# Value products one step later, top-k rounds spread out, and the negated maximum on ScalarE in a hybrid attention and DeltaNet layer

### What does this kernel compute?

```python
hn = rms_norm(h, ln_w)
proj = hn @ w_in
(aq, ak, av, ag, iq, ik, iw, dq, dk, dv, dz, db, da) = jnp.split(proj, split_points, axis=-1)

# indexer: each query keeps its 128 best causal keys, shared by all heads
score = jnp.einsum("bqhs,bqh->bqs", jax.nn.relu(jnp.einsum("bqhd,bsd->bqhs", qib, k_idx)), wb)
_, idx = lax.top_k(jnp.where(causal, score, NEG), 128)
# attention over the kept keys, in query blocks of 128
logits = q . k_sel * (64 ** -0.5)
p = jax.nn.softmax(logits, axis=-1)
o_a = (p @ v_sel) * jax.nn.silu(ag)

# DeltaNet: causal convolution of width 4 and silu on q, k, v, then the chunked delta rule
q_d, k_d, v_d = split(silu(causal_depthwise_conv(concat[dq, dk, dv], dn_conv_w)))
o_d = rms_norm(chunk_gated_delta_rule(l2(q_d), l2(k_d), v_d, beta, g)) * silu(dz)
h = h + concat[o_a, o_d] @ w_out
```

### What was edited?

The value products of pair p-2 stand ahead of the transpositions of pair p-1, instead of those of pair p-1 behind the logits of pair p. In the last step, which has no new pair, three steps of the DeltaNet (dQ 2, dK 0, dec 0) stand ahead of the value products of the last pair; they stood one unit later. The 48 rounds of the search are dealt out by a table over 18 units, instead of 4 for each of the units of aq (block 1) and av (block 2), 3 for each of dk and 1 for each of dq (block 3), and in av they come behind the pair of the unit. The low parts of the two weights made in the units 2 and 3 of av are made in halves, the second behind the pair. ScalarE multiplies the maximum by the negated scale, where VectorE did it.

```diff
--- before.py
+++ after.py
@@ -128,31 +128,50 @@
             if s[2] == AH - 1:
                 plan.append(("causal", s[1]))
     plan.append(("norm", "ak"))
+
+    search = [("topk", qb, i, 16) for qb in range(1, NT) for i in range(16)]
+    rounds = {"aq": (2, 0, 4, 5), "av": (5, 4, 3, 3), "dk": (4, 4, 4, 4), "dq": (1, 1, 1, 1), "dv": (1, 1, 0, 0),
+              "ag": (0, 0, 0, 0)}
+
+    def seek(name, n):
+        for _ in range(rounds[name][n]):
+            plan.append(search.pop(0))
+
     for n in range(4):
         unit("aq", n)
-        plan.append(("topk", 1, n, 4))
         if n == 0:
             plan.append(("root", "ak"))
         if n == 1:
             plan.append(("scale", "ak"))
+        seek("aq", n)
     plan.extend([("kT", j) for j in range(4)])
     plan.append(("norm", "aq"))
+
+    def plan_unit():
+
+        return max(s[1] for s in plan if s[0] == "main") + AHEAD
+
     def pair(p):
 
+        def values(p):
+            plan.append(("av", p))
+            if p % QP == QP - 1:
+                plan.append(("omix", p // QP))
+
+        if p > 1:
+            values(p - 2)
         if p:
             plan.extend([("pt", 2 * p - 2), ("pt", 2 * p - 1)])
         if p < PAIRS:
             plan.append(("qk", p))
-        if p:
-            plan.append(("av", p - 1))
-            if p % QP == 0:
-                plan.append(("omix", p // QP - 1))
+        else:
+            plan.extend([("dQ", 2), ("dK", 0), ("dec", 0)])
+            values(p - 1)
         if p < PAIRS:
             plan.extend([("pn", 2 * p), ("pn", 2 * p + 1)])
 
     for n in range(4):
         unit("av", n)
-        plan.append(("topk", 2, n, 4))
         if n == 0:
             plan.append(("root", "aq"))
             plan.extend([("qT", j) for j in range(4)])
@@ -160,28 +179,25 @@
             plan.append(("scale", "aq"))
         if n >= 2:
             pair(n - 2)
-
-    def plan_unit():
-
-        return max(s[1] for s in plan if s[0] == "main") + AHEAD
+            plan.append(("second_lo", plan_unit()))
+        seek("av", n)
 
     for n in range(4):
         unit("dk", n)
         pair(n + 2)
         plan.append(("second_lo", plan_unit()))
-        plan.extend([("topk", 3, 3 * n + i, 16) for i in range(3)])
+        seek("dk", n)
     for g, before, first in (("dq", "dk", 6), ("dv", "dq", 10), ("ag", "dv", 14)):
         for n in range(4):
             if (g, n) == ("ag", 3):
-                plan.extend([("fourbanks",), ("dK", 0), ("dec", 0)])
+                plan.append(("fourbanks",))
             unit(g, n)
             plan.append(("conv", before, n))
             if (g, n) != ("ag", 3):
                 pair(first + n)
                 plan.append(("second_lo", plan_unit()))
-            if g == "dq":
-                plan.append(("topk", 3, 12 + n, 16))
-            if g == "ag":
+            seek(g, n)
+            if g == "ag" and n != 2:
                 plan.append(("dQ", n))
         if g != "ag":
             plan.append(("silu", before))
@@ -1010,11 +1026,14 @@
                 elif kind == "qk":
                     for i in (2 * a[0], 2 * a[0] + 1):
                         n = (i // AH + 1) * P
-                        act.wait_ge(nmx_ready, i + 1)
+                        if i == 0:
+                            act.wait_ge(q_scale_ready, 2)
+                        wait_out(act, ("qk", i))
+                        nc.scalar.activation(nmx[:, i:i + 1], mx[:, i:i + 1], ACT.Copy,
+                                             scale=q_neg[:, i:i + 1]).then_inc(nmx_ready, 1)
                         if i >= 2:
                             wait_full(act, ("pt", i - 2))
-                        if i == 0:
-                            act.wait_ge(q_scale_ready, 2)
+                        act.wait_ge(nmx_ready, i + 1)
                         nc.scalar.activation(prob[:, i % 2, 0:n], masked[:, i % 2, 0:n], ACT.Exp, bias=nmx[:, i:i + 1],
                                              scale=q_pos[:, i:i + 1], accum_out=p_sum[:, i:i + 1]).then_inc(exp_done, 1)
                 elif kind == "pt":
@@ -1274,11 +1293,6 @@
                         nc.vector.tensor_tensor_reduce(masked[:, i % 2, 0:n], at_bank(key)[:, 0:n], score[:, qb, 0:n],
                                                        1.0, TAKEN, ALU.add, ALU.max, mx[:, i:i + 1]).then_inc(
                                                            free(key), 1)
-                        wait_out(dve, key)
-                        if i == 0:
-                            dve.wait_ge(q_scale_ready, 2)
-                        nc.vector.tensor_scalar(nmx[:, i:i + 1], mx[:, i:i + 1], q_neg[:, i:i + 1], None,
-                                                ALU.mult).then_inc(nmx_ready, 1)
                 elif kind == "pt":
                     i = a[0]
                     n = (i // AH + 1) * P
```

### Where does the old version spend its time?

How to read it: one execution, slowest core, us unless ns; L and a number is a source line. 1 busy time by engine, 2 the same in 40 slices (tenths; PEclk the granted TensorE clock), 3 DMA queues, 4 the chain that set the end, 5 groups by cost and what they waited for, 6 DMA issues and landing times.

```text
span 401.1 us, 8006 instructions
## 1 busy us (share of the span) xinstructions
PE 372.7 (93%) x3082; PEld 298.2 (74%) x3082; DVE 247.4 (62%) x551; ACT 185.0 (46%) x361; POOL 204.5 (51%) x177
## 2 busy tenths in 40 slices
PE   7799999999994999899899999899999688999996
PEld 7589776688873777677577777788888566899875
DVE  1824333699998288889898768779772024235432
ACT  5744545726515225243572574377577123335410
POOL 3558243097393264445657676759669333202410
PEclk9999999999998799999999999999999899999999
DMA  8653311114033013111111123113113610000022
GB/s 261 209 172 90 121 53 54 52 52 143 20 102 106 0 55 99 58 54 52 52 54 52 54 59 100 54 53 106 52 55 104 216 57 5 2 2 2 26 80 105
DMA packets 17205, 30.53 MB, mean 76 GB/s; under 512 B 3416, under 2 KB 3856, under 8 KB 17168
## 3 DMA queue, kind: packets, MB, share of 16 engines
q1 hardware_dynamic: 17168, 30.02, 23.6%
HBM read 27.92 MB, written 2.10 MB: 75 GB/s over the span
## 4 chain that ended last, share of the span: by engine, by line
PE 62%; DVE 23%; issue 7%; ACT 2%; POOL 2%; DMA 2%; SPq 0%; DVEq 0%; POOLq 0%; ACTq 0%
PE bank L641 36%; PE bank L660 6%; DVE arena L1240 5%; DVE arena L1322 5%; DVE small L1239 4%; PE bank L604 3%; PE bank L747 2%; PE bank L728 2%; PE bank L790 2%; DVE arena L1260 2%; DVE arena L1320 2%; PE bank L764 2%; POOL rstd L1473 2%; PE bank L864 2%; DMA arena<-in_x 2%
## 5 line engine op out<-in xcount | busy, mean ns | idle before, releaser
L1467 POOL TENSOR_TENSOR w_lo<-w_raw,w_hi 128x512 fp32r<-128x512 f32 (+1 forms) x89 | 121.3, 1385 | 72.1 <-ACT w_hi L922 71.9
L927 ACT ACTIVATE arena<-bank 128x512 f32<-128x512 f32 (+5 forms) x83 | 42.4, 530 | 99.7 <-PE bank L604 49.2
L641 PE MATMUL bank<-in_hi,w_hi 128*128 128x512 f32 (+2 forms) x168 | 66.7, 397 | 1.5 <-DVE in_lo L1169 1.0
L641 PE MATMUL bank<-w_hi,in_hi 128*128 128x512 f32 x160 | 66.3, 414 | 0.3 <-ACT arena L927 0.3
L1555 POOL TENSOR_SCALAR arena<-arena,small 128x128 f32<-128x128 f32 (+3 forms) x32 | 35.7, 1127 | 59.2 <-DVE small L1305 59.2
L641 PE MATMUL bank<-in_lo,w_hi 128*128 128x512 f32 (+2 forms) x168 | 64.7, 385 | 0.1
L641 PE MATMUL bank<-in_hi,w_lo 128*128 128x512 f32 (+2 forms) x168 | 64.7, 385 | 0.0
L641 PE MATMUL bank<-w_lo,in_hi 128*128 128x512 f32 x160 | 63.0, 394 | 0.0
L641 PE MATMUL bank<-w_hi,in_lo 128*128 128x512 f32 x160 | 63.0, 394 | 0.0
L922 ACT ACTIVATE w_hi<-w_raw 128x1024 fp32r<-128x1024 f32 (+1 forms) x45 | 47.0, 1048 | 26.6 <-PE bank L641 22.3
L1322 DVE SCALAR_TENSOR_TENSOR arena<-arena,cols 128x512 f32<-128x512 f32 x36 | 40.5, 1125 | 1.3
(11 more groups left out here) (179 smaller groups left out, 550.9 us busy)
## 6 DMA issues: line engine op xcount, KB each, us to landing
w_raw<-in_w_in SPq DMA_DIRECT2D x36, 512.0 KB, 3.5
arena<-in_x SPq DMA_DIRECT2D x8, 512.0 KB, 4.9
w_raw<-in_w_out SPq DMA_DIRECT2D x8, 512.0 KB, 3.7
out<-arena SPq DMA_DIRECT2D x8, 256.0 KB, 2.0
w_raw<-in_w_in SPq DMA_DIRECT2D x1, 288.0 KB, 6.6
consts<-constants SPq DMA_DIRECT2D x1, 144.0 KB, 3.9
gate<-constants SPq DMA_DIRECT2D x1, 80.0 KB, 6.0
dnw<-in_dn_norm_w SPq DMA_DIRECT2D x1, 64.0 KB, 5.5
```

Of the source, the lines that this page charges most:

```text
L641: ins = nc.tensor.matmul(dst, a, b, start=(k == k_tiles(name)[0] and m == 0), stop=(k == k_tiles(name)[-1] and m == 2))
L927: nc.scalar.activation(dst, at_bank(key)[:, :] if src is None else src, func, **kw).then_inc(free(key), 1)
L1467: nc.gpsimd.tensor_tensor(w_lo[:, u % SPLIT_RING, c], w_raw[:, u % RAW_RING, c], w_hi[:, u % SPLIT_RING, c].bitcast(F32), ALU.subtract).th ...
```

### How long did it take before?

| what | value |
|---|---|
| median of three runs | 404.4 us (401.9 to 404.79) |
| profiled execution | 402.85 us, span 401.1 us |
| TensorE matmul busy | 372.7 us (93% of the span) |
| VectorE busy | 247.4 us (62%) |
| ScalarE busy | 185.0 us (46%) |
| GpSimd busy | 204.5 us (51%) |
| mean granted clock of TensorE | 0.987 |

### What happened to the run time?

The edit cost 2.2% of the run time.

The changed kernel takes 412.74 us, median of four runs (410.63 to 413.95); the kernel before takes 404.6 us beside it. The ratio is 1.0218 with a 95% interval of 1.0177 to 1.026: it is slower, where it was forecast to be faster; whether by as much as 2% the interval leaves open. The profiled execution took 410.63 us with a span of 408.9 us, 7.8 us more than before.

A forecast was written before the change was run, and what follows sets the result against it. TensorE has almost all of the work where the change acts and stands still for VectorE. Taking 6 us for the hole and 4 us for the rest from 404.4 us gave 394.4 us; predicted 394.5 us, range 390 to 400.

The forecast's parts named there:

- VectorE loses 6.9 us of busy time, so its load falls: In dq: VectorE loses 32 small products, 6.9 us of busy time, so its load falls below TensorE's.
- 4 us: Gain counted for value products one step later, which remove most of about 5 us of waits, and VectorE's lighter load.
- ScalarE's share of 46%: ScalarE, 46% busy, was said to take the small products from VectorE without trouble.
- The rival in the prediction: ScalarE's in-order queue delays 16 pairs' exponentials by about 0.4 us; with the hole moved to dk, near 409 us; slower: 0.03.
- The hole at the end of av goes: End of av, 120 to 130 us: TensorE's 5.1 us idle and 2.2 us of slow clock should go, 7.3 us.
- I count 6 us of it: Gain counted from the 7.3 us of hole and slow clock at the end of av: 6 us.
- the first pair meets three block 2 rounds fewer: In av: the new table puts three block 2 rounds fewer before the first pair, so VectorE reaches it well in time.
- The value products have their operands long before: Value products one step later have operands copied long before, taking most of about 5 us of separate waits for VectorE's copy.

### Why was the prediction wrong?

**The main cause.** The negated maximum on ScalarE makes the kernel slower. Alone, in the kernel before, it takes the time to 411.08 us (ratio 1.016, 1.0115 to 1.0206); taken back out of the changed kernel, it leaves 402.46 us (ratio 0.9967) where the change has 412.74 us. It costs time because VectorE works in order and its next instruction is the reciprocal of the sums of the exponentials. Each pair has two heads. Before, VectorE made the product of the second head while ScalarE was busy with the exponential of the first. Now ScalarE makes each product ahead of the exponential, 0.37 to 0.39 us from start to start, and VectorE stands: 28.1 us at these reciprocals between 100 and 270 us, against 8.0 us before. From the first maximum to the second reciprocal of a dq pair it needs 2.55 us instead of 2.05. With one search round put between the maxima and the reciprocals, and the product still on ScalarE, the waits were 11.2 us and the kernel took 395.96 us.

The pace of VectorE shows the same. Its first maximum of the third pair and of the last pair, before:

```profile
138.18 0.29 DVE L1274 CUSTOM_DVE_ANT_0 arena<-bank,arena 128x128 f32<-128x128 f32 x1
...
250.53 0.69 DVE L1274 CUSTOM_DVE_ANT_0 arena<-bank,arena 128x512 f32<-128x512 f32 x1
```

and after:

```profile
130.95 0.29 DVE L1293 CUSTOM_DVE_ANT_0 arena<-bank,arena 128x128 f32<-128x128 f32 x1
...
260.36 0.68 DVE L1293 CUSTOM_DVE_ANT_0 arena<-bank,arena 128x512 f32<-128x512 f32 x1
```

That is 112.4 us before and 129.4 us after. Read in the same way, it is 120.7 us with only the product moved in the kernel before, 120.0 us with the product put back in the changed kernel, and 112.1 us in the changed kernel with one search round ahead of the reciprocals. So the moved product slows VectorE by 8.3 us over these pairs in the kernel before and by 9.5 us in the changed one. Of the 17 us, some 7 us more are the search rounds that the table moves in between the pairs: their busy time there grows by 7.1 us.

**"VectorE loses 6.9 us of busy time, so its load falls" failed.** It was the step that turned the sign: it stood in the sum as part of a gain of 4 us, and the moved product cost 7 to 10 us. The busy time did fall, from 247.4 to 242.8 us over the kernel. What TensorE waits for is how soon VectorE comes round to the next pair, and that is busy time and waits together. The prediction took ScalarE's share of 46% as proof that it had room. It had room, but not at this place: the product lies between the maximum and the exponential, on the one chain on which VectorE waits. The rival in the prediction named ScalarE's in-order queue, about 0.4 us for each exponential, and 409 us; slower kernels had 3%, and this rival came nearest to what was measured. Its delay was right in size; what it did not have is that VectorE stands still for it.

**Where the lost time shows.** Between 100 and 262 us TensorE idles 13.7 us after and 12.0 us before, only 1.7 us more. The granted clock is 0.94 instead of 0.98, which is 9.7 us instead of 3.2 us. VectorE reaches the third pair 7.2 us earlier than before and the last one 9.8 us later (the lines above). TensorE stands in lumps, waits that lie close together: 3.4 us in two waits between 167 and 172 us, 4.4 us at 192 us, and 2.6 us in three waits from 231 to 238 us among short products. Behind or in each, the clock stands at 0.53, 0.50 and 0.52, close to its lower level of 1.2 GHz, and the next matmuls of 512 columns start 0.43 us apart instead of 0.23 us. Before, 6.9 us of idle time lay between 150 and 262 us in waits of at most 1.7 us, and the clock stayed at 1.00 there.

**"The hole at the end of av goes" was right.** TensorE idled 5.1 us between 120 and 130 us before and 1.2 us after, at a clock of 1.00; the clock of 0.56 behind the hole is gone too. **"I count 6 us of it" failed**, as the size of the term. With the maximum on VectorE, the table and the late value products together gave 1.4 us (402.46 against 403.85 us), where the late value products alone gave 2.2 us (below). With the maximum on ScalarE, too, the kernel with the rounds dealt out as before (410.26 us) was not slower than the one with the new table (412.74 us). So closing the hole by this table gave no time that these runs can tell from nothing. One reason is that the table leaves two rounds ahead of the scaling of ak, where eight stood and VectorE has nothing else to do: it waits 6.3 us there for GpSimd's roots of ak, against 0.4 us before. The rounds come back later, four of them in dk, where each unit had three and now has four. With seven rounds in that gap, three in each unit of dk and the maximum on VectorE, the kernel took 399.74 us, 2.7 us less. The prediction also misread its own table where it said that the first pair meets three block 2 rounds fewer: ahead of it stand four rounds of block 2 instead of twelve, and five of block 1 that stood in aq; together, three rounds of av fewer.

**"The value products have their operands long before" was right, and "4 us" was too much.** Their waits fell from 7.3 us to 1.5 us. Alone, the late value products gave 2.2 us (401.5 against 403.69 us, ratio 0.9956). TensorE comes earlier to the logits of a pair and waits there. The second logits need the bank of a transposition that ScalarE has yet to copy; ScalarE stands at the evacuation of dq, which waits for VectorE's convolution of dk. That wait was 1.66 us before and is 4.0 us with the late value products alone (4.0 us also with the maximum back on VectorE, 4.4 us in the changed kernel, and at most 1.2 us with one search round ahead of the reciprocals), and the clock of 0.71 in its ten us takes 2.9 us more. The idle time of the stretch falls by 4.6 us (12.0 to 7.4) and the clock takes 3.3 us of it back.

**The table loads** were not in the prediction. Before, ScalarE loaded the exponential's table after a silu while it waited for the maximum. A Copy needs no load, so the load now comes between the negated maximum and the exponential, 1.28 us, for the first pair behind each of two silus; the reciprocal's wait at the first is 2.05 us. The Trainium skill, page "ScalarE: Activation LUTs", section "What ACT_TABLE_LOAD costs", gives about 1283 ns for the load itself, and section "Table sets: the hidden batching unit" has copy among the cheap functions that are in every set; the trace agrees with both, at 1283 ns and with the Copy run ahead of the load. An extra exponential ahead of the product moved the loads back and brought 411.61 us, 1.1 us less with intervals that overlap: it stays open how much of the loss they are. VectorE's waits at the reciprocals fell by 2.7 us of 28.1 us, so most of the waits are not the loads.

### What carries over to other kernels?

Before an instruction is moved from a busy engine to an idle one, look at what the busy engine does next: if it then waits for the result of the same chain, it stands for longer than it saved, and its busy time falls while its turn comes later. Put independent work (here a search round) between the request and the instruction that waits for the answer; here that was worth 16 us (ratios 1.0218 and 0.9823), while the moved product cost 7 to 10 us (411.08 against 403.85, 412.74 against 402.46). And when waits are taken out of TensorE, look at the lumps that are left and the granted clock behind them, not only at the idle time: here the late value products took 4.6 us of idle time away and 3.3 us came back as clock.

### What was not expected of the hardware?

A four-tap convolution on VectorE takes very different times, and the longer ones lie beside work of GpSimd. In the changed kernel, with GpSimd idle, and then beside its splitting of a weight from 190.79 us:

```profile
165.69 0.49 DVE L1334 TENSOR_SCALAR arena<-arena,cols 128x512 f32<-128x512 f32 x1
166.21 2.33 DVE L1336 SCALAR_TENSOR_TENSOR arena<-arena,cols 128x512 f32<-128x512 f32 x3
...
190.76 1.58 DVE L1334 TENSOR_SCALAR arena<-arena,cols 128x512 f32<-128x512 f32 x1
192.38 3.21 DVE L1336 SCALAR_TENSOR_TENSOR arena<-arena,cols 128x512 f32<-128x512 f32 x3
```

That is 2.8 us against 4.8 us for the same four instructions, while the rounds of the search keep their 0.68 us. The Trainium skill, page "SBUF — State Buffer", section "Who interferes with whom", says that a VectorE instruction with two SBUF inputs contends with a GpSimd instruction that reads SBUF, and counts tensor_scalar among the instructions that can take the ports which VectorE and GpSimd share. Its section "Summary: rules for kernel authors" says that the second one to issue then blocks until the first has finished. The trace agrees in direction: the three multiply-adds, which read two tensors in SBUF, go from 2.33 to 3.21 us, and the tensor_scalar ahead of them from 0.49 to 1.58 us. No run here took GpSimd's work away from a convolution, so the cause is read from the overlap and not shown by an experiment. It bears on the case: it is for this convolution that ScalarE waits 4.07 us, and TensorE for ScalarE the 4.4 us at 192 us.
